# A hybrid decoder layer on eight cores: slots of the mixer reordered, the last norm in halves, and the sampled tokens' projections in four column groups

## The diff under test

- In the slots TensorE takes q and k first, then the retention scores, v_r, g_r, and U behind them; the retention output of s-1 moves from slot s into slot s+1, behind the scores. P is transposed by TensorE into bank 5 (`pe_PT`), VectorE masks it from there, and SP's transpose of P goes. VectorE does the rotary products ahead of the retention mask, and statistics at the start of the next slot. ScalarE takes v_r, the state and the tanh between its fourth and fifth exponential. POOL's `Sg` moves behind the rotary sums. Max and sink use negated values (one VectorE instruction less).
- Tile 16's down and output projections are issued as four column groups of 256 columns into partitions 0, 32, 64 and 96 of one bank, and VectorE adds the residual in four pieces.
- The very last norm works by halves (`dve_last`), and stores by halves.
- SP's setup loads wait for the first `xT`; the setup matmuls come after seven units, VectorE's setup after four.
- `WO_AT` has 14 places in place of 13; the units with two pairs stay 16.

The core of the diff (renamed buffers, the other copies of a moved call, and allocations are left out):

```diff
-WO_AT = [11, 13, 15, 17, 19, 21, 23, 26, 29, 31, 34, 37, 39]
+WO_AT = [11, 13, 15, 17, 19, 21, 23, 25, 27, 29, 31, 33, 36, 39]
...
         def sp_prog(e):
+            e.wait_ge(sem("ld_xT0"), 32)
             e.dma_start(out=cst[:], in_=consts_d).then_inc(sem("ld_set"), 16)
...
+                if stage == 2 and i == NT - 1:
+                    for dh in range(2):
+                        e.wait_ge(sem("d_last"), dh + 1)
+                        e.dma_start(out=yp[c0:c0 + n, dh * 512:dh * 512 + 512], in_=xr(stage, i)[:, dh * 512:dh * 512 + 512]
+                                    ).then_inc(sem("st_last"), 16)
+                    continue
...
             for s in range(16):
...
                 if s >= 2:
                     pool_gn(e, s - 2)
-                    pool_Sg(e, s - 2)
...
+                if s >= 1:
+                    pool_Sg(e, s - 1)
...
-            for u in range(3 * (NT - done) + 4):
+            for u in range(NINT):
...
+                if t == 16:
+                    for j in range(NJ):
+                        for c in range(4):
+                            ins = e.matmul(ps[32 * c:32 * c + NS, 2 * (i % 3), 0:256], lhsT=actT[g][:, j, lc:lc + n], rhs=wdn[:, j, c * 256:(c + 1) * 256],
+                                           start=(j == 0), stop=(j == NJ - 1))
+                    ins.then_inc(sem("p_dn"), 1)
+                    continue
...
-                if bank == 5 and s > SMP_SLOT + 2:
-                    e.wait_ge(sem("a_sqT"), 1)
+                if bank == 5 and s >= 2:
+                    e.wait_ge(sem("d_PT"), s - 1)
...
+        def pe_PT(e, k):
+            e.wait_ge(sem("d_P"), k + 1)
+            e.wait_ge(sem("a_ct"), ct_until(min(k + 1, 15)))
+            if k == SMP_SLOT + 1:
+                e.wait_ge(sem("a_sqT"), 1)
+            if k == 0:
+                e.wait_ge(sem("t_hT"), 16 * NT)
+            for i in range(8):
+                ins = e.transpose(out=psT16[5][:, i * 128:(i + 1) * 128], in_=Pb[:, i, :], identity=identb[:])
+            ins.then_inc(sem("p_PT"), 1)
...
+            if t == 16:
+                for kc in range(8):
+                    for c in range(4):
+                        ins = e.matmul(ps[32 * c:32 * c + NS, 4, 0:256], lhsT=mT[g][:, kc, lc:lc + n], rhs=wo[:, kc, c * 256:(c + 1) * 256],
+                                       start=(kc == 0), stop=(kc == 7))
...
             for s in range(16):
                 pe_scores(e, s)
+                if s >= 2:
+                    pe_ro(e, s - 2)
+                if s == SMP_SLOT + 2:
+                    pe_sampled_qkT(e)
...
                 if s >= 2:
                     pe_PV(e, s - 2)
+                pe_proj_qk(e, s)
+                if s >= 1:
+                    pe_rs(e, s - 1)
                 pe_proj_vr(e, s)
+                if s >= ST_SLOT:
+                    pe_state(e, 2 * (s - ST_SLOT))
+                pe_proj_gr(e, s)
                 if s >= 1:
                     pe_U(e, s - 1)
-                    pe_rs(e, s - 1)
-                if s >= ST_SLOT:
-                    pe_state(e, 2 * (s - ST_SLOT))
-                pe_proj_qk(e, s)
+                    pe_PT(e, s - 1)
                 if s >= ST_SLOT:
                     pe_state(e, 2 * (s - ST_SLOT) + 1)
-                pe_proj_gr(e, s)
-                if s >= 1:
-                    pe_ro(e, s - 1)
                 pe_proj_v(e, s)
...
             for h in range(8):
-                if h == 7:
+                if h == 4:
+                    act_vr(e, s)
+                    if s >= 2:
+                        act_Sb(e, s - 1)
                     act_tg(e, s)
...
+            if n == NS:
+
+                for c in range(4):
+                    ins = e.scalar_tensor_tensor(out=h[:, c * 256:(c + 1) * 256], in0=src[c], scalar=CS, in1=h[:, c * 256:(c + 1) * 256], op0=ALU.mult, op1=ALU.add)
+                ins.then_inc(sem("d_res"), 1)
...
+        def dve_last(e, own):
+
+            i = NT - 1
...
+            for dh in range(2):
+                c = slice(dh * 512, dh * 512 + 512)
+                if dh == 0:
+                    e.wait_ge(sem("p_last"), 1)
+                else:
+                    e.wait_ge(sem("p_dn"), 2 * NT)
+                own.done(e.scalar_tensor_tensor(out=h[:, c], in0=ps[:, 2 * (i % 3) + dh, :], scalar=CS, in1=h[:, c], op0=ALU.mult, op1=ALU.add))
+                own.wait()
+                own.done(e.bn_stats(out=stt[:, dh, :], in_=h[:, c]))
...
         def dve_PT(e, k):
-            e.wait_ge(sem("t_PT"), 16 * (k + 1))
+            e.wait_ge(sem("p_PT"), k + 1)
...
+            pt = psT16[5].rearrange("p (h q) -> p h q", q=128)
+            e.tensor_tensor(out=PTm[:, 0, :, :], in0=pt, in1=trib[:, 0, :].unsqueeze(1).to_broadcast([128, 8, 128]), op=ALU.mult)
...
             for s in range(16):
                 if s >= 2:
-                    dve_gn(e, s - 2, own)
+                    dve_stats(e, s - 2, own)
                 if s >= 1:
                     dve_rec(e, s - 1, own)
+                if s >= 2:
+                    dve_gn(e, s - 2, own)
                 dve_E(e, s, own)
                 if s >= 1:
                     dve_P(e, s - 1)
+                dve_rot(e, s)
+                if s >= 1:
                     dve_scm(e, s - 1)
-                dve_rot(e, s)
+                    dve_S(e, s - 1)
                 dve_sgr(e, s)
                 if s >= 1:
-                    dve_S(e, s - 1)
                     dve_PT(e, s - 1)
-                    dve_stats(e, s - 1, own)
```

More of the change, by code:

```diff
@@ L371, in build_nc, with quarters @@
         psT16 = [ps[:, b, :].bitcast(BF16) for b in range(8)]
+        def quarters(b):
+            return [ps[32 * c:32 * c + NS, b, 0:256] for c in range(4)]
         def two(b, n):
+            if n == NS:
+                return quarters(b)
             return ps[0:n, b:b + 2, :].rearrange("p a b -> p (a b)")
@@ L1083, in pe_prog @@
             e.wait_ge(sem("set_done"), 1)
-            for u in range(3, NU):
+            for u in range(7, NU):
                 pe_unit(e, 0, u)
@@ L1241, in act_prog @@
         def act_prog(e):
-            for u in range(3):
+            for u in range(7):
                 act_unit(e, 0, u)
@@ L1267, in act_prog @@
                 act_E(e, s)
+                if s == SMP_SLOT + 2:
+                    e.wait_ge(sem("p_sqT"), 1)
+                    e.copy(out=qkT32[:].rearrange("p a b -> p (a b)"), in_=ps[:, 5, 0:256]).then_inc(sem("a_sqT"), 1)
                 for _ in CT_SLOT[s]:
@@ L1299, in act_prog @@
                     if i == 0:
+                        act_Sb(e, 15)
                         act_on(e, 14)
@@ L1410, in dve_E @@
             q = sm[:, s % 2]
-            own.done(e.tensor_reduce(out=q[:, 0, :], in_=x[:], axis=AX.X, op=ALU.max))
+            own.done(e.tensor_reduce(out=q[:, 0, :], in_=x[:], axis=AX.X, op=ALU.max, negate=True))
             own.wait()
-            own.done(e.tensor_tensor(out=q[:, 0, :], in0=q[:, 0, :], in1=sinkb[:], op=ALU.max))
+            own.done(e.tensor_tensor(out=q[:, 1, :], in0=q[:, 0, :], in1=nsink[:], op=ALU.min))
             own.wait()
-            e.tensor_tensor(out=q[:, 4, :], in0=sinkb[:], in1=q[:, 0, :], op=ALU.subtract)
-            e.tensor_scalar(out=q[:, 1, :], in0=q[:, 0, :], scalar1=-1.0, scalar2=None, op0=ALU.mult).then_inc(sem("d_max"), 1)
+            e.tensor_tensor(out=q[:, 4, :], in0=sinkb[:], in1=q[:, 1, :], op=ALU.add).then_inc(sem("d_max"), 1)
         def dve_scm(e, k):
@@ L1474, in dve_rec @@
             e.wait_ge(sem("a_exp"), s + 1)
-            own.done(e.tensor_tensor(out=q[:, 5, :], in0=q[:, 2, :], in1=q[:, 3, :], op=ALU.add))
+            own.done(e.tensor_tensor(out=q[:, 0, :], in0=q[:, 2, :], in1=q[:, 3, :], op=ALU.add))
             own.wait()
-            e.reciprocal(out=q[:, 5, :], in_=q[:, 5, :]).then_inc(sem("d_rec"), 1)
+            e.reciprocal(out=q[:, 0, :], in_=q[:, 0, :]).then_inc(sem("d_rec"), 1)
         def dve_P(e, s):
@@ L1564, in dve_sampled_P @@
             e.wait_ge(sem("a_sexp"), 1)
-            own.done(e.tensor_tensor(out=sm[:, 0, 5, 0:1], in0=sm[:, 0, 2, 0:1], in1=sm[:, 0, 3, 0:1], op=ALU.add))
+            own.done(e.tensor_tensor(out=sm[:, 0, 0, 0:1], in0=sm[:, 0, 2, 0:1], in1=sm[:, 0, 3, 0:1], op=ALU.add))
             own.wait()
-            own.done(e.reciprocal(out=sm[:, 0, 5, 0:1], in_=sm[:, 0, 5, 0:1]))
+            own.done(e.reciprocal(out=sm[:, 0, 0, 0:1], in_=sm[:, 0, 0, 0:1]))
             own.wait()
-            e.tensor_scalar(out=psb[:], in0=es_t[:], scalar1=sm[:, 0, 5, 0:1], scalar2=None, op0=ALU.mult).then_inc(sem("d_sP"), 1)
+            e.tensor_scalar(out=psb[:], in0=es_t[:], scalar1=sm[:, 0, 0, 0:1], scalar2=None, op0=ALU.mult).then_inc(sem("d_sP"), 1)
         def dve_state(e, b):
@@ L1580, in dve_prog @@
             own = Own(e)
+            for u in range(4):
+                dve_unit(e, 0, u)
             e.wait_ge(sem("ld_set"), 16 * 7)
```

(4 more changed lines are left out.)

82 lines of the change are left out of this document (48 added, 34 removed).

## What the kernel has to compute

```python
h = LN1(ALPHA*h + 0.5*SwiGLU_1(h))
h = LN2(ALPHA*h + W_o[ sig(ga)*(A(h) W_ao) + sig(gb)*(R(h) W_ro) ])
h = LN3(ALPHA*h + 0.5*SwiGLU_2(h))
```

## The kernel as it stood

| | us |
|---|---|
| median of 3 runs | 1524.64 |
| lowest, highest | 1524.18, 1524.67 |
| the profiled execution | 1526.24 |
| its span, first to last instruction of core 0, the slowest | 1524.7 |
| the other seven cores' spans | 1511.6 to 1518.4 |
| TensorE busy | 1410.4 |
| VectorE, ScalarE, POOL busy | 702.4, 347.9, 288.3 |

### One profiled run, no edit

How to read it: one execution, slowest core, us unless ns; L and a number is a source line. 1 busy time by engine, 2 the same in 40 slices (tenths; PEclk the granted TensorE clock), 3 DMA queues, 4 the chain that set the end, 5 groups by cost and what they waited for, 6 DMA issues and landing times.

```text
span 1524.7 us, 21933 instructions; the slowest of 8 cores (1511.6 to 1524.7 us)
## 1 busy us (share of the span) xinstructions
PE 1410.4 (93%) x7759; PEld 738.6 (48%) x7759; DVE 702.4 (46%) x1165; ACT 347.9 (23%) x859; POOL 288.3 (19%) x312
## 2 busy tenths in 40 slices
PE   5999999999999877787789999999899999999996
PEld 2555555554444433344344444654555555544442
DVE  0222212225455687888674466665222222235554
ACT  1111111111111554555442222222111111100000
POOL 2010001001121142333234222220111111011111
PEclk9999999999999998999789999999999999999998
DMA  9393235114998244333229723372645546132221
GB/s 153 64 164 63 49 63 83 56 30 116 183 170 184 48 61 62 61 71 69 64 53 163 162 82 98 105 178 65 117 89 110 117 111 139 53 116 99 111 110 56
DMA packets 122763, 150.54 MB, mean 99 GB/s; under 512 B 81912, under 2 KB 85760, under 8 KB 122368
## 3 DMA queue, kind: packets, MB, share of 16 engines
q1 hardware_dynamic: 105632, 95.09, 24.1%
q0 software_dynamic: 17024, 54.05, 21.7%
HBM read 154.20 MB, written 32.09 MB: 122 GB/s over the span
## 4 chain that ended last, share of the span: by engine, by line
PE 85%; DVE 9%; issue 2%; DMA 2%; ACT 1%; POOL 0%; DVEq 0%; POOLq 0%; ACTq 0%; SPq 0%
PE ps L802 40%; PE ps L821 21%; PE ps L1043 4%; PE ps L934 4%; PE ps L927 3%; PE ps L1007 3%; PE ps L1012 3%; PE ps L1023 2%; PE ps L1028 1%; DVE E L1404 1%; PE ps L991 1%; DMA hT<-xT 1%; DVE PTm L1450 1%; PE ps L941 1%; DVE PTm L1449 1%
## 5 line engine op out<-in xcount | busy, mean ns | idle before, releaser
L802 PE MATMUL ps<-hT,wup 128*128 128x512 bf16 (+2 forms) x3520 | 620.1, 339 | 24.9 <-DMA hT<-xT 17.8
L802 PEld LDWEIGHTS ps<-hT,wup 128*128 128x128 bf16 x3520 | 345.4, 98 | 298.6 <-issue 29.0
L1362 DVE TENSOR_TENSOR actT<-sg,ps 128x512 bf16<-128x512 f32 (+2 forms) x220 | 128.5, 584 | 457.4 <-ACT sg L1153 457.0
L821 PE MATMUL ps<-wdn,actT 128*128 128x512 bf16 (+1 forms) x1496 | 323.8, 379 | 3.8 <-DVE actT L1362 2.5
L821 PEld LDWEIGHTS ps<-wdn,actT 128*128 128x128 bf16 (+1 forms) x1496 | 145.1, 97 | 182.4 <-issue 6.9
L1153 ACT ACTIVATE sg<-ps 128x512 f32<-128x512 f32 (+2 forms) x220 | 113.3, 515 | 507.3 <-PE ps L802 505.9
L600 POOL TENSOR_TENSOR mvt<-mvt,cst 128x1 f32<-128x1 f32 x51 | 59.0, 1157 | 478.2 <-DVE mvt L1380 478.2
L1373 DVE SCALAR_TENSOR_TENSOR xr<-ps,xr 128x1024 f32<-128x1024 f32 (+1 forms) x34 | 41.6, 1224 | 129.5 <-PE ps L821 129.5
L927 PE MATMUL ps<-w1b,hT 128*128 128x512 bf16 x128 | 44.9, 514 | 33.7 <-DVE E L1404 33.7
L718 POOL TENSOR_TENSOR mT<-ma,tb 128x512 bf16<-128x512 f32 (+2 forms) x40 | 51.3, 1284 | 101.2 <-DVE tb L1500 83.9
L934 PE MATMUL ps<-w1b,hT 128*128 128x512 bf16 x256 | 65.0, 412 | 0.0
(11 more groups left out here) (170 smaller groups left out, 1268.0 us busy)
## 6 DMA issues: line engine op xcount, KB each, us to landing
wup<-f1u POOLq DMA_DIRECT2D x22, 512.0 KB, 7.5
wup<-f2u POOLq DMA_DIRECT2D x22, 512.0 KB, 5.6
xr<-xp SPq DMA_DIRECT2D x16, 512.0 KB, 4.2
res<-xr SPq DMA_DIRECT2D x16, 512.0 KB, 6.6
xm<-res SPq DMA_DIRECT2D x16, 512.0 KB, 3.4
res<-xm SPq DMA_DIRECT2D x16, 512.0 KB, 2.7
xr<-res SPq DMA_DIRECT2D x16, 512.0 KB, 3.4
yp<-xr SPq DMA_DIRECT2D x16, 512.0 KB, 2.6
```

The costliest lines, as they stand in the source:

```text
L802: ins = e.matmul(ps[:, b + half, 0:n], lhsT=wup[(j + 2) % 6][:, kc, half, :], rhs=hT[g][:, kc, :], start=(kc == 0), stop=(kc == 7))
L821: ins = e.matmul(ps[0:n, 2 * (i % 3) + dh, :], lhsT=actT[g][:, j, lc:lc + n], rhs=wdn[:, j, dh * 512:(dh + 1) * 512], start=(j == 0), stop ...
L1362: e.tensor_tensor(out=actT[g][:, j, :], in0=sg[u % 3][:, 0:n], in1=ps[:, 2 * pair_of(f, u) + 1, 0:n], op=ALU.mult).then_inc(sem("d_act"), 1)
```

## Timing with the edit

Change in run time: -4.2%.

1461.69 us, the median of 4 runs (1458.77 to 1462.38), against 1524.64: a ratio of 0.9584 [0.9566, 0.9603], 63 us faster. The profiled execution took 1458.77 us with a span of 1457.20, on core 7. The forecast was 1470 in 1453 to 1498.

| stretch | before | after | difference | prediction |
|---|---|---|---|---|
| to the first down projection | 330.23 | 330.80 | +0.6 | -1.5 |
| first down projection to the copy of slot 1 | 192.67 | 184.80 | -7.9 | -6.9 |
| that copy to the first gate | 270.60 | 227.18 | -43.4 | -32 |
| gates and second up projection | 553.48 | 545.24 | -8.2 | -5.5 |
| second down projection | 163.12 | 156.04 | -7.1 | -6.9 |

What follows compares the result with a forecast made beforehand. In the slots VectorE and TensorE wait for each other; outside them TensorE's own work mostly bounds. Slots 32, sampled tile's downs 13.8, handover 5.5, start 1.5 and tail 1.6 sum to 54.4: 1524.6 to 1470 us, range 1453 to 1498.

Steps and rivals of the forecast that it cites:

- The order of the slots: Slots between first copy and gates: VectorE stops waiting for q, k, tanh and scores, except for S; 32 us saved.
- The masks: Two masks of P per slot, read from PSUM: 2.45 us the pair against 2.29, adding some 2 us in all.
- The stall at the gates' load: In the slots, a gates' weight load ahead of a qkT transposition: stall of some 4 us, 2.3 left.
- U and the clock: In the slots, S waits 0.7 us for U in eight slots, 6 in all; lower clock charged 10 in four.
- Column groups: Sampled tile's down projections: four groups side by side, 30 ns a matmul, 2.6 us each; 6.9 us saved, twice.
- Rival C: Sampled tile's projections: column groups held by issue at 57 ns a matmul, total 1476 us; chance 0.08.
- Handover: Gates to second up projection: 5.1 us wait goes, output projection saves 2.5, denser gates give back 2; 5.5 us saved.
- Start: Kernel start: setup loads wait behind x, covered by seven units; 1.5 us saved, between 0 and 2.3.
- Tail: After the last matmul: first half's residual and statistics move under TensorE's matmuls, store starts earlier; 1.6 us saved.
- A: Slots: clock keeps falling, each slot loses 1.8 us, 27 in place of 10; total 1487 us; chance 0.18.
- B: Slots: TensorE stays at 1.2 GHz throughout, every slot 21.50 us; total 1555 us; chance 0.05.
- D: Slots: qkT transposes behind the retention output land late, 2 us a slot over 14 slots; 1498 us; chance 0.07.

Runs made afterwards that it cites:

- the run with U early: Changed kernel with both late weight loads (gates, second up projection), U directly behind the retention scores and sampled states later: 1443.15 us, 0.9456 of the kernel before.
- run with late loads: Changed kernel with POOL's two gate weight loads issued only after the same slot's q, k transposition has landed: 1454.94 us, 0.9528 of the kernel before.
- the comparison on the same five cores: Changed kernel with the start of the kernel before, against the changed kernel run again, on cores 0, 1, 3, 5 and 7: 1461.55 us against 1463.21.
- the base: The changed kernel run again without any edit, beside other runs: 1463.21 us, 0.9598 of the kernel before.
- P by DMA: Changed kernel with P transposed by DMA into SBUF again and the masks read from there, new slot order kept: 1466.34 us, 0.9614 of the kernel before.

## Afterwards

### Why the prediction was right, and where its steps missed

**The order of the slots: right.** L1442's wait of 42.9 us is 1.6, the middle slots are under 15 us, the later ones under 17, S waits for U as walked, and TensorE's P transposition never holds up VectorE. The main claim, that VectorE's own work becomes the length of a slot, is shown by the masks computed twice in part: 0.88 us of 1.37 added. With sampled states a slot was 14.58 us while VectorE was busy for 12.8 to 13.3, and the run with U early took these slots to between 13.8 and 14.6 where the clock stayed full: there TensorE's order counted too.

**The masks: mis-sized, by the choice between the ends.** The prediction took the upper price, 1.225 each, "because the source is what differs"; they take 0.683, the lower. The pair costs 20.5 us in the stage where it cost 34.3: 13.8 less in place of 1 to 2 more. The Trainium skill's page "VectorE: DVE Perf Modes" has both answers: by its section "Why PSUM operands drop a tier" 16-bit data from PSUM may still go at up to two per cycle, and the trace agrees (1024 elements a partition in 0.68 us, as for the fastest mask out of SBUF); the 1x of its tier table would give twice that, and no mask out of PSUM took it. Where the old 2.29 for the pair came from is told in the last section.

**The stall at the gates' load: missed.** "It is now needed later, I leave 2.3": it cost 11.2 us (24.94 - 13.76). The prediction counted how late the transposition is needed, and not that the two transfers would still go out together: before, the load went out 0.18 us ahead of the transposition (570.71, 570.89), which landed after 10.1 us; now 0.15 us behind it, and it lands after 14.8. SP's issue is tied to the retention output, POOL's stands behind `Sg`, and both come up at the same time. The run with late loads gave 9.3 back.

**U and the clock: sizes.** S waited 15.9 us, 10.2 of it outside the long slot, against 6; it also waited in slots without sampled states, 0.2 to 0.6 us, where the walk had none. The clock was charged 10 in four slots; in this execution one slot besides the long one and the last, 697.28 to 713.54, stood below 1.00: 16.26 us at 0.90, which is 1.7. So the slots' 43.4 came from 17.0 less work, where a little more was expected, and 26.4 less waiting, where 33 were expected: the error in the masks was larger than those in the waits, and of the other sign. That 1470 came as near as 8 us is in part luck: a saving that the prediction had left out paid for waits that it had not seen.

**Column groups: right.** 2.51 us, 28.5 ns a matmul, predicted 2.6 at 30, and 0.98 for the output projection. Rival C is out. The Trainium skill's page "TensorE: Matmul & The Clock Gate" (Wait — 56ns, not 53.3ns?) names some 62 ns per matmul where hardware decode is off; the 28.5 ns here are below that, and no run here shows which way the decode is set.

**Handover: right in size, not in its working.** 8.2 us came from this stretch against 5.5. The 5.1 us wait went and the gates' wait for VectorE's product fell from 2.4 to 0.2, where the denser gates were charged 2; but a new wait of 4.6 came, which the prediction did not have. With the output projection's 2.6 these make 5.3; the rest of the 8.2 is in smaller waits, such as 1.3 us of TensorE for VectorE's products ahead of the up projection, which are gone. The new wait's cause, the weight load beside a transposition, is shown by the run that issues it later.

**Start: wrong in sign.** 1.5 us gain predicted, 0.6 loss seen in the profiled executions, 1.5 loss in the comparison on the same five cores. The cover held: "seven units last some 25 us, which covers the loads" is borne out, as the loads landed at 41.4 and the setup matmuls came at 44.68, with the same 1.7 us around them as before. Two other steps failed. The loads ahead of x cost the first matmul 0.55 us on the same five cores, where 1.5 was predicted. And the fifth unit now waits for the second group of x, a term that the prediction did not have: 0.4 to 2.0 us on five cores of the base; in the run with U early, which has the same start, the profile names that load on all five, 0.65 to 2.6 us. In the kernel before, the stand for the setup matmuls came ahead of that unit, and no wait for x followed; now it comes behind, and both are paid.

**Tail: right.** 1.5 of 1.6 us.

**Rivals.** A and B: the clock of the stage is 0.96, and no slot but the stalled one is over 16.3. D: the late transposition existed, in one slot, with the load beside it and not from the retention output in front of it: with the loads late, and that output still in front, all land within 3.9 us.

### What to carry to other kernels

When an order is changed, list for each bulk transfer which small, awaited transfer will now be issued beside it; a wait that puts it behind the small one's landing cost one line here and gave some 7 to 10 us, and then 8 more. Give a new operand's price to both ends, and ask which property of it (its width or its memory) the nearest row shares: here the width decided. Before a spread in a row's durations is taken for a price, look at what ran beside the dear ones. When an undone part shows no difference, look at the stage before believing it: two effects of opposite sign can meet.

### What the hardware showed unexpectedly

A DMA transposition that lands in 3.1 us took 12.4 to 16.7 in five runs with a 768 KB load issued 0.15 or 0.16 us behind it, 5.6 with the load 0.60 us behind it and 7.1 with 0.71: being issued first does not protect it. With 2 MB issued 0.28 or 0.29 us behind, it took 15.8 and 20.1, but 6.7 in the run with 13 places, so the distance alone does not settle it. The Trainium skill's page "DMA: Bandwidth & Descriptors" (Queues, rings and completion order) has each DMA engine take turns between the queues, packet by packet; by that rule a transposition of many small packets (over 1000 below 512 bytes in the 3 us of one in the run with late loads) waits a turn at each. The delay agrees with that in direction, and no run here measured the turns.

The masks out of SBUF spread from 0.68 to 1.76 us, before and with P by DMA; out of PSUM the 30 of the stage took 0.68 each. All the dear ones had a tensor operation of POOL beside them. Two masks of the run with P by DMA, and one of the changed kernel:

```profile
540.20 1.04 POOL L706 TENSOR_TENSOR Sg<-Sst,cst 128x512 f32<-128x512 f32 x1
540.57 1.22 DVE L1524 TENSOR_TENSOR PTm<-PT,trib 128x1024 bf16<-128x1024 bf16 x1
541.71 0.68 DVE L1525 TENSOR_TENSOR PTm<-PT,trib 128x1024 bf16<-128x1024 bf16 x1
```

```profile
555.12 0.68 DVE L1529 TENSOR_TENSOR PTm<-ps,trib 128x1024 bf16<-128x1024 bf16 x1
555.16 1.05 POOL L697 TENSOR_TENSOR Sg<-Sst,cst 128x512 f32<-128x512 f32 x1
```

In the kernel before, the second mask took 1.75 or 1.76 us in the seven slots up to 644 us, where POOL worked beside it, and 0.68 in the next eight, where it did not. With P by DMA all nine masks without POOL beside them took 0.68, the others 0.69 to 1.76. Out of PSUM every mask took 0.68 or 0.69, though all had POOL beside them, most for their whole length. By these rows the 13.8 us that the masks gave back are what POOL's work beside them had cost; no run took POOL's work away to test it.
